# Four reorderings in a two-block transformer kernel: context start, pooling LayerNorm, idle matmuls, final store

### What is the reference?

```python
# attention of layer 0: keys of the modulated context and of the modulated latent rows
hx = modulate(x, sh1, sc1); hc = modulate(h_ctx, csh1, csc1)
k_c, v_c = project_kv(hc, w_qkv)
q_l = apply_rope(project_q(hx, w_qkv), cos, sin)
...
# layer 1: windowed means minus the row, four groups of 256 columns
outs.append(mean - hf[..., g * POOL_GROUP:(g + 1) * POOL_GROUP])
y = jnp.einsum('bsgi,gio->bsgo', pooled, w_pool).reshape(B, S, D) * pool_scale
x = layer_norm(ALPHA * x + g1 * y_lat, ln_g[i, 0], ln_b[i, 0])
x = layer_norm(ALPHA * x + g2 * swiglu(modulate(x, sh2, sc2), ffn_w_in[i], ffn_w_out[i]), ln_g[i, 1], ln_b[i, 1])
...
# end of the second block
ple_gate = jax.nn.sigmoid(rms_norm(x, norm_ple[i]) @ w_ple_gate[i])
x = x + ple_gate * (p[i] @ w_ple[i])
```

### Which lines change?

- Head: ScalarE and VectorE handle subs 8, 9 and 10 before the first context tile instead of sub 8 alone; TensorE runs the query matmuls (0, 3) before the first context transposes instead of behind them, and has two zero matmuls behind each of steps 1 and 2 instead of one behind step 1.
- Pooling stage: VectorE's `affine(0)` moves into the residual of tile 1, `affine(1)` to the former place of `affine(0)`, both `scaled` move; ScalarE converts subs 6 and 7 before `sd(1, 1)`; TensorE runs five idle matmuls instead of two before the x3 transposes.
- End: the last product is no longer split into column halves for tile 0; its gate product, its add and its store are each one operation of 1024 columns instead of two of 512.

```diff
--- before.py
+++ after.py
@@ -508,11 +508,10 @@
             rows_of(SUBS["down"], a["w_down_2"][0], 0, F2 // P)
             rows_of(SUBS["pg"], a["w_ple_gate_2"][0], 0, KT)
             rows_of(SUBS["ple"], a["w_ple_2"][0], 0, 2)
-            for i in range(4):
-                t, lo = i // 2, i % 2 * CW
+            for i, (t, lo, hi) in enumerate(((0, 0, D), (1, 0, CW), (1, CW, D))):
                 sp.wait_ge(x_done, i + 1)
-                sp.dma_start(out[0, t * P:(t + 1) * P, lo:lo + CW], x[:, t, lo:lo + CW]).then_inc(out_done, 16)
-            sp.wait_ge(out_done, 16 * 4)
+                sp.dma_start(out[0, t * P:(t + 1) * P, lo:hi], x[:, t, lo:hi]).then_inc(out_done, 16)
+            sp.wait_ge(out_done, 16 * 3)
 
 
         @block.gpsimd
@@ -720,10 +719,10 @@
                 hi_x(c, *mc(c))
                 adv(2 * c + 1)
             mc = modulated(0, 0, 1)
-            adv(8)
+            for j in range(8, 11):
+                adv(j)
             hi(GROUPS["ctx"], cH[:, 0:2, :], mod=mc(0))
-            for j in range(9, 12):
-                adv(j)
+            adv(11)
             for j in range(1, 4):
                 hi(GROUPS["ctx"] + j, cH[:, 2 * j:2 * j + 2, :], mod=mc(j))
             for j in range(12, 16):
@@ -926,14 +925,14 @@
             for j in range(2, 4):
                 adv(n + j)
             sd(1, 0)
-            for j in range(4, 6):
+            for j in range(4, 8):
                 adv(n + j)
             sd(1, 1)
             for j in range(4):
                 act.wait_ge(t_done, GROUPS["pool"] + j + 1)
                 nc.scalar.activation(aH[:, 2 * j:2 * j + 2, :], pbank(j).rearrange("p (k s) -> p k s", k=2), ACT.Copy)\
                     .then_inc(t_hi, 1)
-            for j in range(6, 10):
+            for j in range(8, 10):
                 adv(n + j)
             ln_x3()
             swiglu(1)
@@ -1343,10 +1342,9 @@
                 V.tensor_reduce(stat[:, b:b + 2], score_pair(r), AXX, ALU.max, negate=True).then_inc(s_max, 1)
 
             n = SUBS["qkv"]
-            adv(8)
+            for j in range(8, 11):
+                adv(j)
             low_ctx(0)
-            for j in range(9, 11):
-                adv(j)
             rotate(UNITS["q"], n + 7, False)
             low_ctx(1)
             adv(11)
@@ -1537,6 +1535,9 @@
                         links[0] += 1
                         if (t, b) == (0, 0):
                             adv(first + 3)
+                        elif (t, b) == (1, 0):
+                            dve.wait_ge(pool_h, 1)
+                            affine(0)
 
                 def pooled(t):
                     up = UNITS["pool"]
@@ -1616,12 +1617,12 @@
                 hidden(1, halves[1])
                 for j in range(2):
                     low(j)
+                scaled(0)
                 vec_put(IN_FF0 - 1)
                 for j in range(2, 4):
                     low(j)
-                dve.wait_ge(pool_h, 1)
-                affine(0)
-                scaled(0)
+                dve.wait_ge(pool_h, 3)
+                affine(1)
                 dve.wait_ge(ln_x, TT + 1)
                 pooled(0)
                 spread(0)
@@ -1630,13 +1631,11 @@
                 rstd(2, 0)
                 hat(0, halves[0], hat_half)
                 hat(0, halves[1], ln_hat)
-                dve.wait_ge(pool_h, TT + 1)
-                affine(1)
+                scaled(1)
                 adv(first + 4)
                 low_x3(0, 0, 0)
                 adv(first + 5)
                 low_x3(0, 0, 1)
-                scaled(1)
                 low_x3(0, 1, 0)
                 adv(first + 6)
                 low_x3(0, 1, 1)
@@ -1982,16 +1981,15 @@
             adv(SUBS["ple"])
             lo(GROUPS["p"], pL[:, :, :], pH[:, :, :], k_hi=hcount[0])
             adv(SUBS["ple"] + 1)
-            for i in range(4):
-                t, b = i // 2, i % 2
-                columns = slice(b * CW, (b + 1) * CW)
-                if b == 0:
-                    dve.wait_ge(half_done, 2 * TT + t + 1)
+            for t, columns in ((0, slice(0, D)), (1, slice(0, CW)), (1, slice(CW, D))):
+                if (t, columns.stop) == (1, CW):
+                    dve.wait_ge(half_done, 2 * TT + 1)
                 else:
                     product_done("ple", t)
                 dve.wait_ge(acc_out, UNITS["pg"] + t + 1)
                 gt = gate[:, t, columns]
-                link(V.tensor_tensor(gt, pair(UNITS["ple"] + t)[:, b, :], gt, ALU.mult))
+                gb = gt.rearrange("p (b c) -> p b c", c=CW)
+                link(V.tensor_tensor(gb, pair(UNITS["ple"] + t)[:, columns.start // CW:columns.stop // CW, :], gb, ALU.mult))
                 V.tensor_tensor(x[:, t, columns], x[:, t, columns], gt, ALU.add).then_inc(x_done, 1)
 
 
@@ -2262,13 +2260,12 @@
                 mod_select(s + 1)
                 x_group(s + 1)
                 q_mm(1, s, range(2, 4))
-                if s == 1:
-                    zero_mm(1, 5)
+                zero_mm(2, 4 + s % 2)
+            q_mm(0, 3)
             pe.wait_ge(ctx_in, 16)
             ctx_group(0)
-            q_mm(0, 3)
+            q_mm(1, 3)
             ctx_group(1)
-            q_mm(1, 3)
 
             def heads(unit):
 
@@ -2445,7 +2442,7 @@
                         pe.wait_ge(ln_hat, TT + t + 1)
                     group(GROUPS["x3"] + 2 * t + j, [x[:, t, (4 * j + k) * P:(4 * j + k + 1) * P] for k in range(4)])
 
-            idle_mm(2)
+            idle_mm(5)
             x3_groups(0)
             idle_mm(5)
             swiglu(1, "x3")
@@ -2654,8 +2651,7 @@
 
             rows_mm(SUBS["pg"], UNITS["pg"], aH, aL, KT, GROUPS["rms2"],
                     hooks={(5, 0): tile_ready("rms2", xn, xn_ready, 3 * TT), (1, 1): p_group})
-            pe.wait_ge(t_lo, GROUPS["p"] + 1)
-            rows_mm(SUBS["ple"], UNITS["ple"], pH, pL, 2, GROUPS["p"], halves=(0, 1))
+            rows_mm(SUBS["ple"], UNITS["ple"], pH, pL, 2, GROUPS["p"], halves=(1,))
 
 
 _INS = ["x", "c", "ctx", "c_ctx", "w_mod", "b_mod", "ln_g", "ln_b", "attn_w_qkv", "attn_lambda", "attn_subln_g",
```

### What does the profiler show before the change?

One profiled execution on the slowest core, in us unless ns is written; L12 is line 12 of the kernel. 1 busy time (PEld: TensorE's weight loads), 2 busy tenths in 40 slices (PEclk: granted clock), 3 DMA queues, 4 the chain that ended last, 5 costly groups with the idle time before them and its releaser, 6 DMA issues.

```text
span 1140.8 us, 15463 instructions
## 1 busy us (share of the span) xinstructions
PE 1125.9 (99%) x6357; PEld 946.6 (83%) x6357; DVE 767.2 (67%) x898; ACT 574.6 (50%) x801; POOL 62.5 (5%) x121
## 2 busy tenths in 40 slices
PE   8999999999999999999999999999999999999998
PEld 4677866789998888999978878886888889998886
DVE  2497488889799797975544856455657667664444
ACT  3542367464444336644443677464765365553342
POOL 0011130001111101000000000000000000000000
PEclk9999999999999999999999999999999999999999
DMA  9986560769998956885554798785634447555540
GB/s 328 379 283 251 186 175 31 243 210 329 350 345 314 327 192 199 267 257 179 184 184 126 173 234 180 155 172 128 174 111 148 148 159 241 183 181 192 189 157 37
DMA packets 120567, 236.77 MB, mean 208 GB/s; under 512 B 5665, under 2 KB 61282, under 8 KB 120370
## 3 DMA queue, kind: packets, MB, share of 16 engines
q1 hardware_dynamic: 105984, 184.89, 53.0%
q0 software_dynamic: 14224, 50.64, 12.8%
q10 hardware_dynamic: 290, 0.26, 0.1%
HBM read 234.72 MB, written 1.05 MB: 207 GB/s over the span
## 4 chain that ended last, share of the span: by engine, by line
PE 88%; DVE 5%; SPq 3%; DMA 2%; ACT 1%; issue 1%; DVEq 0%; ACTq 0%
PE ps L2007 19%; PE ps L2009 18%; PE ps L2008 18%; PE ps L2049 8%; PE ps L2050 8%; PE ps L2048 8%; PE ps L2154 2%; SPq L464 1%; DVE wL L1165 1%; SPq L461 1%; DMA raw<-in_attn_w_qkv 1%; PE ps L2293 1%; PE ps L2332 1%; PE ps L2204 1%; DVE rt L1318 1%
## 5 line engine op out<-in xcount | busy, mean ns | idle before, releaser
L1165 DVE TENSOR_TENSOR wL<-raw,wH 128x1024 fp32r<-128x1024 f32 x326 | 395.1, 1222 | 245.9 <-ACT wH L637 244.9
L637 ACT ACTIVATE wH<-raw 128x1024 fp32r<-128x1024 f32 x326 | 340.1, 1057 | 370.7 <-PE ps L2009 220.5
L2007 PE MATMUL ps<-wH,aH 128*128 128x512 f32 x576 | 229.3, 398 | 5.1 <-DVE rt L1318 2.5
L2008 PE MATMUL ps<-wL,aH 128*128 128x512 f32 (+1 forms) x592 | 229.1, 387 | 0.0
L2009 PE MATMUL ps<-wH,aL 128*128 128x512 f32 x576 | 224.8, 390 | 0.0
L2048 PE MATMUL ps<-aH,wH 128*128 128x256 f32 x768 | 219.4, 286 | 0.0
L2050 PE MATMUL ps<-aH,wL 128*128 128x256 f32 x768 | 217.3, 283 | 0.0
L2049 PE MATMUL ps<-aL,wH 128*128 128x256 f32 x768 | 217.3, 283 | 0.0
L2048 PEld LDWEIGHTS ps<-aH,wH 128*128 128x128 f32 x768 | 147.4, 192 | 1.0 <-issue 1.0
L2049 PEld LDWEIGHTS ps<-aL,wH 128*128 128x128 f32 x768 | 147.4, 192 | 1.0 <-issue 1.0
L2050 PEld LDWEIGHTS ps<-aH,wL 128*128 128x128 f32 x768 | 147.4, 192 | 0.0
(11 more groups left out here) (346 smaller groups left out, 1290.8 us busy)
## 6 DMA issues: line engine op xcount, KB each, us to landing
raw<-in_ffn_w_in SPq DMA_DIRECT2D x88, 512.0 KB
modraw<-in_w_mod POOLq DMA_DIRECT2D x80, 512.0 KB, 6.6
raw<-in_w_in SPq DMA_DIRECT2D x32, 1024.0 KB
raw<-in_ffn_w_out SPq DMA_DIRECT2D x22, 1024.0 KB
raw<-in_w_up SPq DMA_DIRECT2D x16, 1024.0 KB
raw<-in_w_down SPq DMA_DIRECT2D x16, 1024.0 KB
mod<-in_w_mod SPq DMA_DIRECT2D x8, 1024.0 KB, 11.8
raw<-in_attn_w_qkv SPq DMA_DIRECT2D x8, 1024.0 KB
```

Source lines behind the costliest of these rows:

```text
L637: nc.scalar.activation(wHigh(n), raw[:, (n // 2) % RAW, (n % 2) * 1024:(n % 2) * 1024 + 1024], ACT.Copy).then_inc(w_hi, 1)
L1165: V.tensor_tensor(wL[:, n % WL, :], raw[:, (n // 2) % RAW, (n % 2) * 1024:(n % 2) * 1024 + 1024], wHigh(n).bitcast(fp32), ALU.subtract).th ...
L2007: T.matmul(outp, xh, h, start=first, stop=False, skip_group_check=part_of)
L2008: T.matmul(outp, xh, l, start=False, stop=False, skip_group_check=part_of)
```

### How fast was the old version?

| | |
|---|---|
| median of 3 runs | 1142.7 us (1142.53 to 1142.77) |
| profiled execution | 1142.77 us, span 1140.8 us, granted clock 0.998 |
| busy share of the span | PE 99%, PEld 83%, DVE 67%, ACT 50%, POOL 5% |
| chain that ended last | PE 88%, DVE 5%, SPq 3%, DMA 2%, ACT 1%, issue 1% |
| DMA, mean | 208 GB/s; 392 GB/s from 40 to 60 us |
| VectorE TENSOR_TENSOR, 128x1024 (L1165) | mean 1222 ns |
| ScalarE ACTIVATE, 128x1024 (L637) | mean 1057 ns |

### What was expected?

The prediction took TensorE, busy 99% of the span at full clock, as the bound, without later slack; head 0.4, affine 0.9, idle matmuls 0.7 and tail 1.1 sum to +3.1 us, so 1145.8 us, range 1144.4 to 1147.2.

### Did it help?

Run time went up by 0.51%.

| | before | after |
|---|---|---|
| median of 6 runs | 1142.62 us | 1148.11 us |
| lowest to highest | 1141.55 to 1143.05 | 1145.93 to 1150.08 |
| profiled execution | 1142.77 us, clock 0.998 | 1145.89 us, clock 0.998 |
| span of the profiled execution | 1140.8 us | 1144.1 us |

The ratio of after to before is 1.0051, 95% interval 1.0039 to 1.0063: slower by 5.5 us in the median. The profiled execution of after is one of its shortest; it is 3.1 us slower than the profiled one of before. So two things need an explanation: what adds 3.1 us at an equal mean clock, and what adds 2.4 us more to the median.

A forecast was written before the change was run, and what follows sets the result against it.

The forecast's parts named there:

- ScalarE's two earlier conversions leave only a place in which it idled: Pool stage: converting two subs earlier on ScalarE only fills its idle time; no price was given.
- The affine pass on VectorE costs 0.9 us: Pool stage: a 1.28 us affine enters VectorE's chain, with 0.31 us to spare, that releases the second window pass: +0.9 us.
- TensorE is busy at the full granted clock: Whole kernel: TensorE is busy 99% of the span at the full granted clock, so each place's path is read separately.
- Three more idle matmuls ahead of the transposes of the normalised rows: Pool stage: three more idle matmuls in TensorE's queue ahead of the x3 transposes, 0.23 us each: +0.7 us.
- The head, where conversions moved ahead of the first context tile: Head: key matmuls start about 2 us later, eating time TensorE waited anyway; extra zero matmuls fall mostly into waits: +0.4 us.
- The end, where tile 0 is multiplied, added and stored in one piece: Tail: the first output tile needs its whole product, so the last add ends near 1139.4 us instead of 1138.35: +1.1 us.
- Later stages have no slack: After each changed place: later stages cannot give a delay back, so the delays sum in full.

### Why the prediction missed the size

The forecast was slower by 3.1 us, to 1145.8 us (1144.4 to 1147.2); the measured median was 1148.1 us, slower by 5.5 us (ratio 1.0051, 1.0039 to 1.0063). The direction was right, the size was not.

**The main cause.** In the pooling stage ScalarE was told to convert two weight tiles ahead of a 0.28 us square root. Their DMA landed only at 425.5 us, so the root, whose input was there at 426.0 us, came at 427.4 us. VectorE needs the root to finish the rows of the second tile, and TensorE needs these rows for its second window pass, the 16 matmuls that add them to the windowed means. TensorE's wait before this pass grew from 0.60 to 2.39 us, and the granted clock fell to 1.2 GHz more often and for longer. With ScalarE's order alone put back the changed kernel took 1144.6 us, 3.5 of the 5.5 us less; with ScalarE's order alone changed in the kernel before, the median was 1146.1 us against 1142.8.

1. *"ScalarE's two earlier conversions leave only a place in which it idled": the step that failed.* The forecast gave the move no price. Alone in the kernel before it cost 3.3 us in the median. It was not free because the place that the conversions moved into lies ahead of the square root. The trace of before shows ScalarE idle for 3.85 us there, with nothing that says the weights were in. They were not: ScalarE waited 4.09 us for the DMA, then worked 2.0 us. The trace of before did hold a warning: the DMA engines were busy throughout that place (share 1.00 to 1.10 from 422 to 430 us), and only from 430 to 432 us did their share fall to 0.27.

2. *"The affine pass on VectorE costs 0.9 us": of the right size on VectorE, but not on top of the late root.* With the affine pass VectorE reached the last half of the residual 0.8 us later, counted from its statistics before it (1.80 us behind them instead of 1.01). With ScalarE's order put back TensorE waited 1.13 us ahead of the window pass instead of 0.60 us. Beside the late root the pass costs little, since VectorE waits for the root anyway: 1.54 us without the affine pass, 0.94 us with it. The second window pass came 1.8 us later relative to the first one, where 0.9 us was forecast.

3. *"TensorE is busy at the full granted clock": the second miss.* The mean of 0.998 hid a stretch of 3.4 us at half the clock in this very stage. In the profiled executions of the kernels the clock was low there for 3.4, 6.8 or 10.2 us. So a delay of TensorE in this place can cost more than its length. With eight idle matmuls put into TensorE's wait, and the late root left as it was, the median fell from 1148.1 to 1144.5 us and the mean clock was 0.999 or 1.000 in every execution. The kernel before took 1141.7 us in its executions with the mean clock at 1.000 and 1144.3 us in those at 0.996. The Trainium skill, "TensorE: Matmul & The Clock Gate", section "What's actually happening", says that the throttled state is the default, that activity releases it, and that the timing of the change does not start anew with the kernel and so differs from run to run. The runs agree that activity in the wait kept the clock up and that executions of one kernel differ.

4. *Three more idle matmuls ahead of the transposes of the normalised rows, +0.7 us: right.* The transposes started 2.84 us later than in the kernel before, where the idle matmuls in front of them started 2.15 us later. With two instead of five in the changed kernel, the median was 1147.8 us and the low clock stayed, so they are not its cause.

5. *The head, where conversions moved ahead of the first context tile, +0.4 us: right in size.* It left 0.3 us at 83 us. The first key products did start later, by 2.6 us, and used up the 1.72 us that TensorE had waited for the rotation of the first query bank. The forecast gave the further zero matmuls no price of their own: one call is two instructions at starts 0.43 us apart, 0.9 us in all, and the delay was gone by 83 us but for these 0.3 us.

6. *The end, where tile 0 is multiplied, added and stored in one piece, +1.1 us: right.* From the product of tile 0 to the last add it was 4.45 us instead of 3.52 us, +0.9 us; with the end alone put back the median was 1147.2 us, 0.9 us less.

7. *"Later stages have no slack": nearly right.* 0.5 us came back at 924 us, where ScalarE's wait for a weight DMA in the kernel before (0.90 us) shrank to 0.41 us.

At the equal mean clock of 0.998 the kernels are 3.3 us apart: 0.3 (head) + 1.8 (second window pass) + 0.7 (idle matmuls) - 0.5 (given back) + 0.9 (end) = 3.2 us. That this is near the forecast sum of 3.1 us is luck, since the 1.8 us term was forecast as 0.9 us and the 0.5 us as nothing. The other 2.2 us of the median are executions with more low clock: after had 8 of 21 at 0.994 to 0.995, before none of 27. What decides in one execution whether the clock stays low for one stretch or three is open.

### What carries over to other kernels?

Before moving an operation that waits for a load ahead of a small one on the same engine, ask when its DMA lands, and not only whether the engine is idle there: an engine may be idle while the data for its next work is not in yet. Where TensorE waits in the middle of a stage, read the granted clock in slices of 1 or 2 us and over several executions: the wait may not be the whole price. Matmuls that nobody reads, put into a wait that cannot be removed, may pay for themselves (here 1148.1 to 1144.5 us). Whether they would also help the kernel before, with its wait of 0.60 us and its mean clock of 0.996 to 0.997 in 11 of 27 executions, was not run.

### What did the runs show of the hardware?

- The low stretches of the granted clock lasted 3.4, 6.8 and 10.2 us in different kernels' profiled executions, all beginning between 427 and 429 us, during TensorE's wait for the second window pass or within 1.4 us behind it. In one of them, the changed kernel with two idle matmuls instead of five, TensorE was busy all the time from 430 us on, and the clock still was 0.50 up to 437.8 us.
- The time of one kernel varied with the mean clock: the kernel before took 1141.1 to 1146.0 us over 27 executions, with a median of 1141.7 us at 1.000 and 1144.3 us at 0.996.
- A matmul of 128x512 on plain f32 data that was not rounded (`zero_mm`) was recorded as two instructions of 0.59 us in the median, at starts 0.43 us apart; one of the rounded kind (`idle_mm`) is one instruction of 0.39 us, at starts 0.23 us apart.
